# Layer 0's output projection inside the gated-linear-attention block

**Trace summary.** The page is one execution under the profiler, slowest core; times in us unless marked ns, Lnnn a source line. Parts: engine busy times, 40 slices in busy tenths (PEclk is TensorE's granted clock), DMA queues, the critical chain, the costliest instruction groups (busy, mean ns, idle before and its releaser), DMA issues. The chain is left out here.

```text
span 3328.2 us, 35350 instructions
## 1 busy us (share of the span) xinstructions
PE 2948.6 (89%) x13465; PEld 1682.1 (51%) x13465; DVE 992.7 (30%) x2132; ACT 495.9 (15%) x868; POOL 89.3 (3%) x148
## 2 busy tenths in 40 slices
PE   6999998979995999999978869987996996979995
PEld 4676766633332677676752254445445443533333
DVE  1202131021112232210045564446456443221113
ACT  2012110021111111001021121121112110021113
POOL 0000000000000000000000000000000000000000
PEclk9999968989996999999988779987997998989997
DMA  3333415189995533343319918955991995388994
GB/s 120 111 117 103 152 44 191 27 322 370 351 384 218 185 116 99 97 137 117 123 44 404 413 66 328 405 199 187 402 382 50 368 408 210 136 317 353 375 389 148
DMA packets 287073, 745.95 MB, mean 224 GB/s; under 512 B 45440, under 2 KB 89052, under 8 KB 277700
## 3 DMA queue, kind: packets, MB, share of 16 engines
q1 hardware_dynamic: 273756, 673.85, 54.7%
q0 software_dynamic: 8960, 65.02, 4.9%
q10 hardware_dynamic: 4224, 5.24, 0.4%
HBM read 673.04 MB, written 196.82 MB: 261 GB/s over the span
## 5 line engine op out<-in xcount | busy, mean ns | idle before, releaser
L2406 DVE SCALAR_TENSOR_TENSOR ring<-ring,small,psum 128x512 f32<-128x512 f32 x512 | 355.7, 744 | 409.5 <-PE psum L2340 408.7
L1127 PE MATMUL psum<-x_norm,ring 128*128 128x320 f32 x1280 | 350.3, 436 | 4.0 <-DVE x_norm L286 4.0
L1127 PEld LDWEIGHTS psum<-x_norm,ring 128*128 128x128 f32 x1280 | 245.3, 192 | 107.9 <-issue 8.4
L1755 PE MATMUL psum<-x_norm,ring 128*128 128x320 f32 x1024 | 279.2, 435 | 6.1 <-DMA ring<-in_l_w_up 6.1
L353 PE MATMUL psum<-x_norm,ring 128*128 128x320 f32 x1024 | 278.7, 436 | 4.0 <-DVE x_norm L286 4.0
L1755 PEld LDWEIGHTS psum<-x_norm,ring 128*128 128x128 f32 x1024 | 195.5, 191 | 88.4 <-DMA ring<-in_l_w_up 6.6
L353 PEld LDWEIGHTS psum<-x_norm,ring 128*128 128x128 f32 x1024 | 196.2, 192 | 86.5 <-issue 6.4
L353 PE MATMUL psum<-arena,ring 128*128 128x320 f32 x768 | 210.3, 437 | 14.7 <-DMA ring<-in_l_w_down 8.4
L2340 PE MATMUL psum<-ring 72*128 72x512 bf16 x512 | 182.1, 406 | 31.7 <-DVE ring L2406 22.5
L2329 PE MATMUL psum<-ring,x_norm 128*32 128x256 f32 x2048 | 173.2, 412 | 29.3 <-DMA ring<-in_state_mlstm_C 28.7
L686 PE MATMUL psum<-ring,x_norm 128*64 128x512 f32 x896 | 197.0, 595 | 0.0
(11 more groups left out here) (418 smaller groups left out, 2785.0 us busy)
## 6 DMA issues: line engine op xcount, KB each, us to landing
ring<-in_state_mlstm_C SPq DMA_DIRECT2D x256, 512.0 KB, 8.0
out_s_m_C<-ring SPq DMA_DIRECT2D x256, 512.0 KB, 6.8
ring<-in_l_w_up SPq DMA_DIRECT2D x64, 1024.0 KB, 5.2
ring<-in_moe_w_gate SPq DMA_DIRECT2D x112, 512.0 KB
ring<-in_moe_w_up SPq DMA_DIRECT2D x112, 512.0 KB
arena<-in_moe_w_down SPq DMA_DIRECT2D x112, 512.0 KB
arena<-in_moe_w_gate SPq DMA_DIRECT2D x96, 512.0 KB
arena<-in_moe_w_up SPq DMA_DIRECT2D x96, 512.0 KB
```

Source lines behind the costliest of these rows:

```text
L1127: mm = pe.matmul(m.psum[:, t, 0:T], slots[:, s, k, t * P:(t + 1) * P], m.XN[:, KPS * s + k, :], start=(s == 0 and k == 0), stop=(s == SLOT ...
L1755: mm = pe.matmul(m.psum[:, t, 0:T], slots[:, s, k, t * P:(t + 1) * P], m.XN[:, KPS * s + k, :], start=(s == 0 and k == 0), stop=(s == SLOT ...
L2406: dve.scalar_tensor_tensor(part_c, part_c, wcol[:, h, bass.ds(b, 1)], m.psum[:, 5 + e, :], ALU.mult, ALU.add).then_inc(updated, 1)
```

**Starting point.**

| what | before |
|---|---|
| median of 3 runs | 3326.33 us (3321.7, 3330.8, 3326.33) |
| span of the profiled execution | 3328.2 us |
| TensorE busy | 2948.6 us (89%) |
| VectorE busy | 992.7 us (30%) |
| ScalarE busy | 495.9 us (15%) |
| data moved by DMA | 745.95 MB, mean 224 GB/s |
| attention's chunk steps in the span | 439.7 to 503.5 us |
| output projection's matmuls in the span | 518.8 to 658.5 us |

**Computes.**

```python
def step(S, inp):                                   # one chunk of the attention
    qc, kc, vc, gc = inp
    bc = jnp.cumsum(gc, axis=2)
    o = jnp.einsum('bhtd,bhde->bhte', qc * jnp.exp(bc), S)
    ...
    o = o + jnp.einsum('bhts,bhse->bhte', att, vc)
    bl = bc[:, :, -1:, :]
    S = jnp.exp(bl[:, :, 0, :])[..., None] * S + jnp.einsum('bhsd,bhse->bhde', kc * jnp.exp(bl - bc), vc)
    return S, o
...
yb = head_rmsnorm(o, gla_norm_g) * jax.nn.silu(g.astype(jnp.float32))
y = jnp.concatenate([ya, yb], axis=-1).astype(xn.dtype) @ w_out      # (320 x 2048) @ (2048 x 2048)
...
x = x + y.astype(x.dtype)
```

**Patch.** The output projection is cut into 32 steps, each with eight of the 16 row blocks for one of the 16 output tiles. Steps 0 to 15 need only `ya` and are placed in the chunk loop, two for each chunk, into bank 7; steps 16 to 31 need `yb` and run after the gating, in banks 6 and 7 in turn. Each step's sum is added to the residual by VectorE, so there are 32 additions where there were 16. Weights come in 16 units of 1 MB (eight row blocks by 256 columns, in pieces of 1 KB where there were pieces of 2 KB) into three buffers, the first three at the start of `gla`. The outer products rotate over banks 5 and 6. The separate `linear` call and its wait move into `gla`.

```diff
--- before.py
+++ after.py
@@ -287,7 +287,7 @@
                                      self.rstd, ALU.mult, ALU.mult).then_inc(self.normed, 1)
 
 
-def linear(nc, m, weights, kc, rhs, copy_to=None, conv=None, norm=None, stored=None):
+def linear(nc, m, weights, kc, rhs, copy_to=None, conv=None, norm=None):
 
 
 
@@ -330,9 +330,6 @@
                     else:
                         sp.wait_ge(tile_done[s // kg], i * TPB)
                     load(i, s)
-            if stored is not None:
-                sp.wait_ge(stored, 16 * (B + 1))
-
         @block.tensor
         def _(pe):
             if norm:
@@ -1343,22 +1340,56 @@
     def out(c, h):
         return m.psum[32 * h:32 * h + 32, c // 2, DV * (c % 2):DV * (c % 2) + DV]
 
+    w_out = I["l0_w_out"][0].rearrange("(half k p) n -> half p k n", k=8, p=P)
+    units = [view(m.xn, 0, 8, 256), view(m.xn, 2048, 8, 256), view(m.spare, 0, 8, 256)]
+
     names = """v_turned v_kept k_turned k_kept scored masked blocks_made queries_made keys_made upd taken o_done squared reduced var root
-    inverted intra scaled_act scaled_dve turned gated""".split()
+    inverted intra scaled_act scaled_dve turned gated out_done out_added yb_made""".split()
     with ExitStack() as ctx:
         (v_turned, v_kept, k_turned, k_kept, scored, masked, blocks_made, queries_made, keys_made, upd, taken, o_done, squared, reduced, var,
-         root, inverted, intra, scaled_act, scaled_dve, turned, gated) = (ctx.enter_context(signal(m, n)) for n in names)
+         root, inverted, intra, scaled_act, scaled_dve, turned, gated, out_done, out_added, yb_made) = (
+            ctx.enter_context(signal(m, n)) for n in names)
+        out_landed = [ctx.enter_context(signal(m, f"out_landed{i}")) for i in range(3)]
         block = ctx.enter_context(nc.Block())
 
         @block.sync
         def _(sp):
+            def load_out(u):
+                if u >= 3:
+                    sp.wait_ge(out_done, 2 * (u - 3) + 2)
+                sp.dma_start(units[u % 3], w_out[u // 8, :, :, 256 * (u % 8):256 * (u % 8) + 256]).then_inc(
+                    out_landed[u % 3], 16)
+
+            for u in range(3):
+                load_out(u)
             for b in range(B):
+                if b:
+                    load_out(b + 2)
                 sp.wait_ge(taken, 8 * b + 8)
                 sp.dma_start(O["s_gla_S"][0, b].rearrange("h d e -> d h e"), ss[:, b, :, :]).then_inc(stored, 16)
             sp.dma_start(O["p_gla_S"][0, 0].rearrange("h d e -> d h e"), sp_).then_inc(stored, 16)
+            for u in range(B + 2, 16):
+                load_out(u)
+            sp.wait_ge(stored, 16 * (B + 1))
 
         @block.tensor
         def _(pe):
+            def project_out(t):
+                u = t // 2
+                if t % 2 == 0:
+                    pe.wait_ge(out_landed[u % 3], 16 * (u // 3) + 16)
+                if t < 16:
+                    if t:
+                        pe.wait_ge(out_added, t)
+                    bank, rows = 7, GA
+                else:
+                    pe.wait_ge(out_added, t - 1)
+                    bank, rows = 6 + t % 2, GG
+                for k in range(8):
+                    mm = pe.matmul(m.psum[:, bank, 0:T], units[u % 3][:, k, P * (t % 2):P * (t % 2) + P],
+                                   proj[:, rows + k, :], start=(k == 0), stop=(k == 7))
+                mm.then_inc(out_done, 1)
+
             for j, (t0, n) in enumerate(TILES):
                 for h in range(H):
                     mm = pe.transpose(m.psum[0:n, 5 + j, h * P:(h + 1) * P], kh[:, h, t0:t0 + n], m.ident[:, :])
@@ -1391,10 +1422,10 @@
                 pe.wait_ge(intra, odd + 1)
 
             def outer(u, heads, keys, values, r0):
-                if u >= 3:
-                    pe.wait_ge(taken, 2 * (u - 3) + 2)
+                if u >= 2:
+                    pe.wait_ge(taken, 2 * (u - 2) + 2)
                 for i, h in enumerate(heads):
-                    mm = pe.matmul(m.psum[:, 5 + u % 3, DV * i:DV * i + DV], keys(h), values(h), start=True, stop=True,
+                    mm = pe.matmul(m.psum[:, 5 + u % 2, DV * i:DV * i + DV], keys(h), values(h), start=True, stop=True,
                                    tile_position=(r0, 0))
                 mm.then_inc(upd, 1)
 
@@ -1404,6 +1435,7 @@
                 for i in range(2):
                     outer(4 * c + i, (2 * i, 2 * i + 1), lambda h: kt[r0:r0 + GC, j, h, :],
                           lambda h: vt[r0:r0 + GC, j, h, :], r0)
+                project_out(2 * c)
                 if c:
                     pe.wait_ge(taken, 8 * (c - 1) + 4)
                     for h in range(H):
@@ -1423,6 +1455,7 @@
                 for i in range(2):
                     outer(4 * c + 2 + i, (2 * i, 2 * i + 1), lambda h: km[s0:s0 + 32, h, b % 4, :],
                           lambda h: vt[s0:s0 + 32, 2, h, :], s0)
+                project_out(2 * c + 1)
             for k in range(5):
                 pe.wait_ge(scaled_act, k + 1)
                 pe.wait_ge(scaled_dve, k + 1)
@@ -1431,6 +1464,9 @@
                         mm = pe.transpose(m.psum[:, k, (2 * i + e) * P:(2 * i + e + 1) * P], o_n[:, 2 * k + i, e * P:(e + 1) * P],
                                           m.ident[:, :])
                 mm.then_inc(turned, 1)
+            pe.wait_ge(yb_made, 1)
+            for t in range(16, 32):
+                project_out(t)
 
         @block.scalar
         def _(act):
@@ -1479,6 +1515,12 @@
                 last = dve.tensor_copy(qm[:, :, b, T_S * (b % 4):T_S * (b % 4 + 1)], qi[:, :, t0:t0 + T_S])
             dve.drain().then_inc(queries_made, 1)
 
+            def add_out(t):
+                dve.wait_ge(out_done, t + 1)
+                x = m.x[:, t % 16, :]
+                bank = 7 if t < 16 else 6 + t % 2
+                dve.tensor_tensor(x, x, m.psum[:, bank, 0:T], ALU.add).then_inc(out_added, 1)
+
             def reduce(k):
                 dve.wait_ge(squared, k + 1)
                 dve.tensor_reduce(ssum[:, 2 * k:2 * k + 2].unsqueeze(2), o_n[:, 2 * k:2 * k + 2, :], AX_X, ALU.add)
@@ -1488,20 +1530,22 @@
                     u = 4 * c + i
                     dve.wait_ge(upd, u + 1)
                     for h in (2 * i, 2 * i + 1):
-                        ps = m.psum[:, 5 + u % 3, DV * (h % 2):DV * (h % 2) + DV]
+                        ps = m.psum[:, 5 + u % 2, DV * (h % 2):DV * (h % 2) + DV]
                         if c == 0:
                             dve.tensor_copy(state(h, 0), ps).then_inc(taken, 1)
                         else:
                             dve.scalar_tensor_tensor(state(h, c), state(h, c - 1), ebl[:, h, c:c + 1], ps, ALU.mult,
                                                      ALU.add).then_inc(taken, 1)
+                add_out(2 * c)
                 b = c
                 for i in range(2):
                     u = 4 * c + 2 + i
                     dve.wait_ge(upd, u + 1)
                     for h in (2 * i, 2 * i + 1):
                         dve.scalar_tensor_tensor(ss[:, b, h, :], ss[:, b, h, :], ebl[:, h, 8 + b:9 + b],
-                                                 m.psum[:, 5 + u % 3, DV * (h % 2):DV * (h % 2) + DV], ALU.mult,
+                                                 m.psum[:, 5 + u % 2, DV * (h % 2):DV * (h % 2) + DV], ALU.mult,
                                                  ALU.add).then_inc(taken, 1)
+                add_out(2 * c + 1)
                 dve.drain()
                 if c >= 3 and c % 2:
                     reduce((c - 3) // 2)
@@ -1525,6 +1569,9 @@
                     y = proj[:, GG:GG + 8, t0:t0 + GC].rearrange("p (h e) t -> p e h t", e=2)
                     dve.tensor_tensor(y, y, m.psum[:, k, 2 * P * i:2 * P * (i + 1)].rearrange("p (e h t) -> p e h t", e=2, h=H),
                                       ALU.mult)
+            dve.drain().then_inc(yb_made, 1)
+            for t in range(16, 32):
+                add_out(t)
 
 
 def final_norm(nc, m, O):
@@ -2451,12 +2498,10 @@
 def build(nc, I, O):
     with ExitStack() as ctx:
         m = Mem(nc, ctx)
-        proj = view(m.arena, 0, IN0C + 1, T)
         setup(nc, m, I)
         first_projection(nc, m, I, O)
         with signal(m, "states_stored") as stored:
             gla(nc, m, I, O, stored)
-            linear(nc, m, I["l0_w_out"][0], DC, lambda k: proj[:, GA + k if k < 8 else GG + k - 8, :], stored=stored)
         moe(nc, m, I, 0)
         mlstm(nc, m, I, O)
         moe(nc, m, I, 1)
```

**Forecast.** TensorE was taken to set the time, at half clock in the attention loop. Gains of 25.6 us (loop and half projection), 5.1 (weight wait) and 1.6 (additions) made 32 us, giving 3294 us, 3284 to 3307 in 8 cases of 10.

**Outcome.** The kernel now needs 0.72% less time.

| what | before | after |
|---|---|---|
| median | 3327.05 us (4 runs, 3321.7 to 3330.8) | 3303.61 us (4 runs, 3298.72 to 3305.78) |
| ratio to before, 95% interval | | 0.9928 [0.9915, 0.9942] |
| span of the profiled execution | 3328.2 us | 3300.7 us |

The kernel became 23.4 us faster; the two profiled executions lie 27.5 us apart.

What follows compares the result with a forecast made beforehand.

Steps and rivals of the forecast that it cites:

- the clock in the loop: Attention loop: dense projection blocks raise TensorE's granted clock from 0.50 to 1.00; loop and half projection 132.6 to 107 us.
- 12.8 us a chunk: Attention loop at full clock: 8.6 us for two projection blocks plus 4.2 us of own work, eight chunks 103 us.
- Two banks cost nothing: Outer products in the loop: two banks add no time, since a block of matmuls lies between their reuses.
- The first chunk: Start of the attention loop: 4 us added because the first chunk starts at half clock.
- The end of the stretch: Behind the loop: the 5.1 us wait for first weights goes, and fewer last additions outside save 1.6 us.
- The other side: Attention loop: clock stays 0.50, a chunk takes 17.2 + 8.0 us, loop 202, kernel about 3389 us; slower given 0.05.

**Why the prediction was nearly right, and where it was not.**

**The main cause: the clock in the loop.** The forecast said that the attention loop ran at half of TensorE's clock, and that blocks of full-size matmuls in it would bring it to full speed. That happened: the granted clock of the loop went from 0.50 (1.2 GHz) over 63.4 us, all recorded busy, to 1.00 (2.4 GHz) from the second chunk on. Loop and moved half of the projection went from 63.7 + 68.9 = 132.6 us to 114.05, 18.6 of the 26.9 us gained up to the next block of the program. With that half run behind the loop instead, and the outer products on three banks again, the clock fell back to 0.50 and the kernel took 3321.9 us instead of 3303.6. With the blocks kept in place but on 32 of 128 rows, which leaves out three quarters of their sums, it was 0.50 and the kernel took 3378.9 us. So it is not idle time that the blocks fill. The Trainium skill (TensorE: Matmul & The Clock Gate, Part 1: The HAM clock gate) says that the engine is throttled by default, that activity releases the throttle, and that the clock has two states, 1.2 and 2.4 GHz. The two levels of the loop, 0.50 before and 1.00 after, agree with the two states.

**The step that failed: 12.8 us a chunk.** The forecast put a chunk at full clock at 8.6 us for its two blocks and 4.2 us for its own work. Measured were 13.85 us in all, which makes the loop 114.05 us instead of 107. The other pieces up to the next block gave 1.7 us more than forecast, so the gain there was 26.9 us instead of 32. The term was mis-sized in two places. The loop's own work was set at 4.2 us, half of the old average of 8.0 us and a little; it measured 4.84. The old average hid that five chunk transitions in seven ran outer products on two different groups of 32 rows side by side (7.45 us a chunk against 8.99 without). With a block of matmuls between the sets that is gone, and half of 8.99 is 4.5. Most of the other 0.3 us is in the outer products: a set of four takes 1.92 us at full clock, more than half of its old 3.56. And a block of eight full-size matmuls takes 4.50 us from its start to the next work instead of 4.31 in a long run of them.

**Two banks cost nothing: half right.** The forecast gave no cost to rotating the outer products over two PSUM banks instead of three. No wait for a bank shows in the changed loop, as forecast. But in the old loop the third bank had a use that the forecast missed, the early start of the next outer products: two banks in the old kernel, with nothing else changed, lengthened the loop from 63.7 to 69.5 us. Whether a third bank would be of use with blocks between the sets was not tried.

**The first chunk: near.** Four microseconds were added for its start at half clock; it took 17.05 us (439.74 to 456.79), 3.2 more than a later one, although it lacks a later chunk's 0.46 us of queries by the prompt's states.

**The end of the stretch: right, with a term left out.** The wait for the first weights was put at 5.1 us; the stretch from the loop's end to the next matmul of the projection shrank by 5.5. The last additions gave 1.2 us instead of 1.6. Not forecast: the old projection's start at half clock is gone as well (0.61 granted in its first 4 us, 1.00 in the first 9 us of the second half now), so the matmuls behind the loop shrank by 70.6 us instead of 68.9.

**The other side.** Had the clock stayed at 0.50, the forecast says, the kernel would have taken 3389 us. The run with blocks on 32 rows shows a loop of this kind and what it costs: 3378.9 us.

The medians differ by 23.4 us and the profiled executions by 27.5; the pieces are read from the profiled ones. The interval of the ratio, 0.9915 to 0.9942, is 19 to 28 us and holds both.

**What to carry to other kernels.**

A matmul engine that is recorded busy can still run at half clock (here 63.40 of 63.40 us busy at 0.50); read the granted clock beside the busy time of each stretch before looking for idle time to fill. Work that must be done anyway can pay for itself when it is spread over such a stretch, but not in proportion: with one block of eight a chunk the clock was 0.78 and 33.9 us of added loop bought 34.5 us of work, with two it was 1.00 and 50.3 us bought 68.9. And when an average per step is scaled to another clock, first see whether some steps overlap, as the new order may end that.

**What the runs showed of the hardware.**

- Full rows, not records, went with the full clock. Blocks with the same number of matmuls and the same columns had 1.00 with 128 rows and 0.50 with 32, although TensorE was recorded busy for 182.5 of the loop's 182.5 us from 440 us on in the second case. The Trainium skill (TensorE: Matmul & The Clock Gate, HAM oscillation) tells of a clock that falls when the engine waits between its matmuls. In the old loop it stayed down without such waits (63.40 of 63.40 us busy at 0.50), and with one block a chunk it fell from 1.00 to 0.50 in a stretch of queries and outer products in which the engine was busy for 5.00 of 5.10 us; for this kernel the measurement decides. The fall ahead of the old loop, between 436 and 438 us, did come behind a wait, of 1.17 us.
- Outer products on different groups of 32 rows ran side by side although they belong to different steps: in the old loop the records of one chunk's last set and the next chunk's first alternate, and a chunk took 7.45 us instead of 8.99. The Trainium skill (TensorE: Matmul & The Clock Gate, Part 3: Packing small matmuls) says that several matmuls can run at the same time on different 32x32 tiles of the array. The trace agrees for those transitions in which the rows differ.
- Not tried: in the changed kernel VectorE adds the sum of the loop's last projection step to the residual at 553.83 us and only then starts the sums of the normalisation, at 554.41, though the last outer products were issued at 547.30. Whether another order would hide part of the 9.84 us behind the loop stays open.
